# First expert's products directly behind the branch, the spreading of keys and weights behind them, and products without use in two pauses of the routing

**Profiler page.** The page is one execution under the profiler, slowest core; times in us unless marked ns, Lnnn a source line. Parts: engine busy times, 40 slices in busy tenths (PEclk is TensorE's granted clock), DMA queues, the critical chain, the costliest instruction groups (busy, mean ns, idle before and its releaser), DMA issues.

```text
span 1465.9 us, 15283 instructions
## 1 busy us (share of the span) xinstructions
PE 1281.5 (87%) x5264; PEld 683.3 (47%) x5264; DVE 717.3 (49%) x1553; ACT 533.2 (36%) x1281; POOL 348.4 (24%) x309
## 2 busy tenths in 40 slices
PE   6998899999899988899999778979787878789776
PEld 6884443333333323488898334344343424344322
DVE  4273310010001000388767896666767776666655
ACT  4342121111111111455763534435253444344434
POOL 5810000000000000000000443525344343526430
PEclk9998899999999999999999889989899999989898
DMA  9562799999999999974335999999999999999996
GB/s 357 184 247 118 312 427 401 429 429 430 427 430 427 428 430 425 334 326 149 131 112 202 419 420 406 420 419 403 418 410 420 414 419 400 421 420 419 420 420 278
DMA packets 63979, 531.39 MB, mean 363 GB/s; under 512 B 12072, under 2 KB 14376, under 8 KB 16552
## 3 DMA queue, kind: packets, MB, share of 16 engines
q0 software_dynamic: 36864, 268.45, 44.5%
q1 hardware_dynamic: 27048, 262.09, 44.0%
HBM read 529.47 MB, written 1.97 MB: 363 GB/s over the span
## 4 chain that ended last, share of the span: by engine, by line
PE 62%; DMA 21%; DVE 10%; ACT 4%; issue 2%; SPq 0%; POOL 0%; ACTq 0%; DVEq 0%
PE bank L2010 20%; DMA held<-in_uv,row_of 11%; PE bank L1716 11%; PE bank L799 7%; DMA ring_pair<-in_w_gate_up 6%; PE bank L1636 5%; DMA up_b<-in_w_gate_up 4%; PE bank L1969 4%; PE bank L1756 3%; PE bank L800 2%; DVE held L2617 2%; PE bank L1541 2%; PE bank L1953 1%; PE bank L1887 1%; PE bank L1595 1%
## 5 line engine op out<-in xcount | busy, mean ns | idle before, releaser
L2010 PE MATMUL bank<-held,diags 128*128 128x512 f32 x1024 | 487.4, 634 | 108.2 <-ACT diags L1420 108.0
L1089 POOL DMA_INDIRECT held<-in_uv,row_of x256 | 268.9, 1050 | 589.2 <-PE bank L2010 347.2
L2010 PEld LDWEIGHTS bank<-held,diags 128*128 128x128 f32 x1024 | 203.4, 203 | 387.8 <-issue 227.7
L2284 DVE TENSOR_TENSOR hid<-bank,hid 64x512 f32<-64x512 f32 x32 | 22.2, 695 | 396.7 <-ACT hid L1228 396.7
L2617 DVE SCALAR_TENSOR_TENSOR held<-held,bank 128x1024 f32<-128x1024 f32 x128 | 153.1, 1219 | 96.9 <-DMA held<-in_uv,row_of 96.9
L2617 DVE SCALAR_TENSOR_TENSOR held<-held,gain_row 128x1024 f32<-128x1024 f32 x128 | 153.7, 1223 | 94.0 <-DMA held<-in_uv,row_of 93.9
L1716 PE MATMUL bank<-ring_pair,x_blk 128*64 128x512 f32 x672 | 151.8, 605 | 11.9 <-DMA ring_pair<-in_w_gate_up 11.9
L1415 ACT ACTIVATE gelus<-dots 128x1 f32<-128x1 f32 x256 | 50.9, 199 | 212.1 <-DVE held L2617 211.4
L1420 ACT ACTIVATE diags<-const,hidden 128x128 f32<-128x128 f32 x256 | 102.9, 402 | 62.1 <-PE bank L2010 55.8
L1228 ACT ACTIVATE hid<-bank 64x512 f32<-64x512 f32 x32 | 18.9, 590 | 276.2 <-PE bank L1716 276.2
L1064 POOL COPY x_blk<-xs 128x512 f32 x31 | 19.2, 620 | 416.5 <-PE bank L1716 375.7
(11 more groups left out here) (383 smaller groups left out, 1530.3 us busy)
## 6 DMA issues: line engine op xcount, KB each, us to landing
ring_pair<-in_w_gate_up SPq DMA_DIRECT2D x20, 4096.0 KB, 30.4
ring<-in_w_down SPq DMA_DIRECT2D x32, 2048.0 KB, 21.4
ring<-in_w_in SPq DMA_DIRECT2D x14, 2048.0 KB, 12.0
gate_a<-in_w_gate_up SPq DMA_DIRECT2D x9, 2048.0 KB, 25.2
up_a<-in_w_gate_up SPq DMA_DIRECT2D x9, 1024.0 KB, 26.9
up_b<-in_w_gate_up SPq DMA_DIRECT2D x9, 1024.0 KB, 29.1
ring<-in_w_out SPq DMA_DIRECT2D x4, 2048.0 KB, 7.4
ring_pair<-in_w_gate_up SPq DMA_DIRECT2D x4, 2048.0 KB, 19.1
```

The lines of the kernel that those rows point to most:

```text
L1089: pool.indirect_dma_start(held[b][:, :], None, dram["uv"], bass.IndirectOffsetOnAxis(ap=row_of[:, i:i + 1], axis=0)).then_inc(row_full[b], 16)
L2010: last = pe.matmul(bank[SUM_BANK[t] + half][:, :], diags[i % DIAGS][:, :], held[i % ROWS_HELD][:, D + half * 512:D + (half + 1) * 512], st ...
```

**Timings so far.**

| what | us |
| --- | --- |
| time, median of 3 runs | 1465.04 (1462.52 to 1465.24) |
| span of the profiled execution | 1465.9 |
| TensorE matmuls busy | 1281.5 (87%) |
| VectorE busy | 717.3 (49%) |
| ScalarE busy | 533.2 (36%) |
| chain that ended last: TensorE / DMA / VectorE | 62% / 21% / 10% |
| read from HBM | 529.47 MB |

**Computes.**

```python
def hier_moe(xn, w_gr, b_gr, w_er, b_er, w_gate, w_up, w_down):
    """xn: (B,S,D). Top-1 group, then top-2 experts inside it; sorted block dispatch."""
    ...
    g_idx = jnp.argmax(g_logits, axis=-1)
    ...
    top_v, top_i = lax.top_k(e_logits, TOP_K_IN_GROUP)
    wts = g_prob[:, None] * jax.nn.softmax(top_v, axis=-1)
    eid = (g_idx[:, None] * EXPERTS_PER_GROUP + top_i).reshape(-1).astype(jnp.int32)
    ...
    order = jnp.argsort(eid)
    ...
    def expert_block(args):
        tok_b, e = args
        xb = xpad[tok_b]
        h = jax.nn.silu(xb @ w_gate[e]) * (xb @ w_up[e])
        return h @ w_down[e]
    ...
    y = jnp.zeros((t + 1, d), out.dtype).at[buf_tok].add(out)[:t]
```

**Change tried.** TensorE gives four matmuls of 512 columns into bank 7 between the router and the ranking, and three more between the ranking and the gathering; nothing reads them. The 16 small matmuls that spread keys and weights, and ScalarE's two copies of their results, move from before the branch into both of its sides. In the side taken here TensorE gives them between gate and up of expert 0 and those of expert 1, and ScalarE's copies come behind its first silu. SyncE's queue is not changed.

```diff
+            def keep_rows():
+                for half in range(2):
+                    act.wait_ge(rows_spread, half + 1)
+                    act.activation((key_rows, wt_rows)[half][:, :, :].rearrange("p k t -> p (k t)"),
+                                   bank[4 + half][:, :], ACT.Copy).then_inc(rows_kept, 1)
+
             gathered(0)
-            for half in range(2):
-                act.wait_ge(rows_spread, half + 1)
-                act.activation((key_rows, wt_rows)[half][:, :, :].rearrange("p k t -> p (k t)"),
-                               bank[4 + half][:, :], ACT.Copy).then_inc(rows_kept, 1)
             act.wait_ge(starts_ready, 1)
...
+                keep_rows()
                 gathered(1)
...
                 silu(0, 0)
+                keep_rows()
                 silu(1, 1)
...
             router(1).then_inc(router_done, 1)
 
+            def keep_busy(n):
+
+                for _ in range(n):
+                    pe.matmul(bank[7][:, :], ident, c("iota"), start=True, stop=True)
+
+            keep_busy(4)
             pe.wait_ge(assign_ready, 1)
             both = assigned[:, :, :].rearrange("p t e -> p (t e)")
             pe.matmul(bank[5][:, 0:64], c("before"), both, start=True, stop=True)
             pe.matmul(bank[5][:, 64:128], c("ones"), both, start=True, stop=True).then_inc(rank_done, 1)
+            keep_busy(3)
...
-            pe.wait_ge(diag_built, 1)
-            for i in range(4):
-                for t in range(NT):
-                    o = (i % 2) * T + t * P
-                    last = pe.matmul(bank[4 + i // 2][:, o:o + P], c("ones"), diag[:, i, t, :], start=True, stop=True)
-                if i % 2:
-                    last.then_inc(rows_spread, 1)
+
+            def spread_rows():
+                pe.wait_ge(diag_built, 1)
+                for i in range(4):
+                    for t in range(NT):
+                        o = (i % 2) * T + t * P
+                        last = pe.matmul(bank[4 + i // 2][:, o:o + P], c("ones"), diag[:, i, t, :], start=True, stop=True)
+                    if i % 2:
+                        last.then_inc(rows_spread, 1)
...
+                spread_rows()
                 pe.wait_ge(rows_kept, 2)
                 gather(1)
...
                 gate_and_up_0()
+                spread_rows()
                 gate_and_up(1, 0, 1, 1, True)
```

**Forecast.** The weight stream was taken to bound the kernel from the experts on: 3.8 to 4.8 us late, 1.6 to 2 absorbed, 2 to 3 left, TensorE's about 1 us swallowed; 1467.3 us, range 1464.2 to 1470.5.

**Outcome.** About level: a run takes 0.25% more time than it did.

| | before | changed |
| --- | --- | --- |
| median of 20 runs, us | 1465.42 (1460.99 to 1470.05) | 1468.44 (1466.69 to 1471.91) |
| ratio to before | 1 | 1.0025 (1.0016 to 1.0035) |
| span of the profiled execution, us | 1465.9 | 1470.2 |

The account below looks back on a forecast made before the run.

Parts of the forecast that it names:

- first step: On TensorE ahead of the experts: expert 0 starts 1.8 to 2.8 us earlier than 160.23, at 157.4 to 158.5 us.
- a late stream of weights: On SyncE's queue, which waits for the spreading: the weight stream restarts later, with 2 to 3 us of lateness left over.
- The experts wait for the weight stream: From the start of the experts: a microsecond TensorE is early buys nothing; a microsecond the stream is late is lost.
- The unused products save at most 1.0 us of the gathering: In the gathering, halves 3.79 and 2.56 us: the products may find the clock high, saving at best 1.0 us.
- Expert 0 starts 1.8 to 2.8 us earlier: Expert 0 no longer stands behind 1.95 us of spreading; TensorE gains about 1 us once expert 1 is done.
- Expert 0 takes 7.09 us wherever it stands: In expert 0 on TensorE: its length was put in unchanged, 7.09 us, when timing the end of the moved spreading.
- up_e goes out at 166.4 to 167.5 us: On SyncE's queue: spreading ends after expert 0, 157.4 to 158.5 plus 7.09 plus 1.95; up_e was issued at 158.37 before.
- The stream is 3.8 to 4.8 us late: Weight stream behind up_e: restarts 2.5 to 3.6 us later and carries up_e's 512 KB, 1.2 us, formerly in the pause.
- 1.6 to 2 us of it are absorbed: At 236 to 238 us and neighbours, where the stream ran dry: 1.6 to 2 us that a later stream doesn't lose.

**Why the prediction was right in direction and size, and missed in its first step.**

The prediction was a loss of 2.3 us, to 1467.3 us in a range of 1464.2 to 1470.5; measured were 1468.44 us and a ratio of 1.0025 (1.0016 to 1.0035), 2.3 to 5.1 us. The forecast gave "within 0.2%" a chance of 0.52 and what came, slower by over 0.2%, 0.40. The mechanism, a late stream of weights, is right; how TensorE would do on the way was not. The forecast left 2 to 3 us of lateness, and the stream of the changed kernel is 4.9 us late in its profile. That the time is only 1.1 us beside the forecast is luck in part, as TensorE's longer pause and expert 0 at the lower clock, both not foreseen, made the stream 2 to 3 us later than it had it.

The main cause of the loss: with the spreading (the 16 small matmuls) moved behind expert 0, the queue of weight loads restarts 6.5 us later, counted from the start of the gathering, the products that sort the tokens into xs (20.02 us against 13.50). That queue waits for the spreading before it gives the load of up_e, 512 KB of expert 2's weights, and then the 4 MB for expert 3, and the experts are bound by its stream: expert 30 waits 2.8 us for its load in both kernels. The 6.5 us are the second half of expert 0 (3.4 us) and the spreading (2.0), which now stand in front of the load, and 1.4 us by which expert 0 became slower, less 0.3 us by which it starts earlier. Part of that lateness is made up near 237 us, where the stream ran dry before; behind it the stream is 4.9 us late, by when it has moved the same bytes, and stays so, and expert 30 starts 4.3 us later.

- **The experts wait for the weight stream, so TensorE's gains there buy nothing, and a late stream is lost.** Borne out as far as it was tested. With only the unused products added to the kernel before, the gathering took 4.10 us and not 6.14 and expert 0 started 1.3 us earlier, and the ratio was 1.0011 (0.9997 to 1.0025), so 0.4 us can have been gained at most. But the stream was 1.3 us earlier there, too, and why that bought nothing is open. In the six kernels with a late stream the lateness, 0.9 to 5.0 us at 200 MB, taken as a share of the time, lies inside the interval of the ratio each time.
- **The unused products save at most 1.0 us of the gathering.** Too small: it took 4.10 us and not 6.14. The prediction had the second half, 2.56 us, at the higher clock already, but it takes 2.08 us there.
- **Expert 0 starts 1.8 to 2.8 us earlier, since the spreading is out of its way, and TensorE is about 1 us ahead once expert 1 is done.** This is the step that missed. Its start moved from 9.82 us behind the start of the gathering to 9.54, or to 9.12 with the spreading moved and no unused products, and expert 1 starts 3.2 us later than before (19.92 against 16.71). The spreading had stood in a pause that is there without it: 1.78 us of work and 1.89 us of idle time before; 5.45 us of idle time after, since the gathering ends 2.0 us earlier as well. The prediction took the 1.89 us for the branch and the spreading for an addition to it. What the pause is made of is settled in part. Expert 0 needs xs, and 2.05 of the 5.45 us pass before its last copy is made. Then 1.4 to 3.4 us more pass in all eight kernels, and one of the two queues that carry instructions has three loads of 8 KB between 152.5 and 156 us in the changed kernel, with the first product of expert 0 at 156.33; these are the two queues in that kernel at 152 to 157 us (queue, kind: packets, MB, share of 16 engines):

```profile
q8 instruction: 2, 0.03, 2.7%
q14 instruction: 3, 0.02, 1.6%
```

  The Trainium skill, "Runtime: NRT & Kernel Launch", section "Instruction fetch mechanics", says that a taken branch to code outside the loaded pages has to fetch its target before the engine goes on; these loads agree with that, but no run here shows that they are what TensorE waits for.
- **Expert 0 takes 7.09 us wherever it stands.** Missed too; that it could take longer was not considered. It took 8.47 us: the granted clock was 0.94 at 154 to 156 us and 0.50 at 156 to 158, after an idle time of 5.45 us; with 2.71 us idle it fell as well (8.56 us). With four unused products in the place where the spreading had been, nothing else different, expert 0 took 7.09 us and the ratio was 1.0006 (0.9993 to 1.0019) and not 1.0025 (1.0016 to 1.0035); the two intervals just touch. Not all of that is the clock's: of the 3.3 us by which up_e went out earlier there, 1.96 were an earlier start of expert 0 that did not recur when up_e stood behind the loads for expert 3 (9.19 us, not 7.58). The spreading had kept the clock up for expert 0, in a pause where it cost nothing. By the Trainium skill, "TensorE: Matmul & The Clock Gate", section "What's actually happening", the low level is the default and activity releases it; the trace agrees, with 0.50 at 156 to 158 us behind the pause and 1.00 from 160 us on.
- **up_e goes out at 166.4 to 167.5 us, and the loads for expert 3 behind it.** The mechanism is right. The time, 166.81 us, agrees by accident: in that execution the gathering had begun 3.6 us earlier. Counted from there the forecast was 16.0 to 17.1 us, and 20.02 were measured. The kernel before with that queue held back until the end of expert 0 alone took 1467.23 us, ratio 1.0013 (1.0000 to 1.0026), with the stream 1.6 us late at 200 MB.
- **The stream is 3.8 to 4.8 us late, 1.6 to 2 us of it are absorbed.** The absorption is right, the lateness too small. With the queue held back alone the stream was 3.6 us late at 60 MB, ahead of the stretch near 237 us that was dry before, and 1.5 at 70 MB. In the changed kernel it was 6.9 and then 4.9, so 2.0 us were absorbed there and no more (197 GB/s at 236 to 238 us before, 410 after). Restart and bytes would make 7.7 us (6.5, and 1.2 for up_e's bytes); 0.8 of them are gone by 60 MB, and how is open.
- **That up_e's place in the queue is all of the loss,** a thought the prediction leads to, as it has TensorE ahead: not so. With up_e moved behind the loads for expert 3 those went out nearly as early as before, and the ratio was still 1.0019 (1.0006 to 1.0031), since expert 1 ended 2.8 us late and the load for expert 4 waits for it. With up_e there and the pause filled it was 1.0007 (0.9993 to 1.0021), at 1465.44 us, and the stream 0.9 us late. How the loss splits between the queue's order and TensorE's lateness the ratios do not tell: their intervals are 0.0024 to 0.0028 wide.

**What to carry to other kernels.**

Work that stands in an engine's pause is free as long as the pause has another cause: before moving it away, look at what else that pause waits for, and at whether the work is what keeps TensorE's clock up through it. And before moving work to a later place, follow everything that waits for it, above all a queue in program order: here one load of 512 KB that waited for 16 small matmuls held back 4 MB that had no need of them. Where two profiles differ ahead of the change, count from an event just in front of it, and compare a stream by when it has moved the same bytes: that agreed to 0.1 us where the start of one product differed by 1.6.

**What the runs showed of the hardware that was not expected.**

- In these eight profiles the granted clock was 0.50 in front of expert 0 behind idle times of 2.71, 5.08 and 5.45 us of TensorE, and stayed at 1.00 behind those of at most 1.89 us (spreading ahead of the branch, or pause filled). At the lower level its 32 products of 512 columns took 8.4 to 8.6 us and not 7.09, since the clock came back on the way. The length of the idle time alone doesn't decide it: in front of expert 30 the clock held behind 1.50 us (7.09 us, the queue held back alone) and fell behind 1.53 us (8.78 us, up_e behind the loads for expert 3), as two stretches of the latter show:

```profile
576.00:578.00 2.00, 1.70 (x6) 0.70 (x8) 0.00 (x0) 0.00 (x0) 0.00 (x0) 0.72 1.01 430
578.00:580.00 2.00, 2.00 (x6) 0.60 (x4) 0.00 (x0) 0.00 (x0) 0.00 (x0) 0.50 0.98 410
```

- The clock of stretches that the edits don't touch varies from execution to execution: the 32 small products of the router took 5.09 us in the profiled execution of the kernel before and 3.66 in that of the changed one, and the products of expert 30, behind their wait for weights, between 7.09 and 10.09 us in the eight profiles.
